# Short TensorE products in parts of 32 output partitions, compact near levels in HGRN2, and the sample attention's parts moved, in a hybrid decoder step on eight cores

## The diff under test

- HGRN2, `level_product` and `take_level`: for levels 0 to 5, whose blocks are at most 32 positions, only the four diagonal stretches (32 keys by 16 queries) are computed, each to its own 32 output partitions, and kept side by side in a compact tile `near` of 128 by 4 by 16. Masks are compacted once. At level 6 four copies move `near` into `att`, which is set to zero once ahead of all steps.
- HGRN2 `outputs`, and attention's `weigh` for groups 0 and 1: each product is made as four products of 32 output partitions. `score` of group 1 is made as two of 64.
- Behind the last attention step: the low halves of the weights come from VectorE instead of GpSimd; ScalarE's weight work of a step comes ahead of the sample's parts; the parts start one step later, the last ones two, so that this stretch has two steps more; loads of the sample's keys and values are issued later and spread; the split of `o_a` is made in the attention phase instead of the finish phase.

```diff
--- before.py
+++ after.py
@@ -732,6 +732,10 @@
         att = past_c[0][:, 0:2 * P].rearrange("p (c t) -> p c t", c=4)
+        near = past_c[0][:, 2 * P:2 * P + CH // 8].rearrange("p (c t) -> p c t", c=4)
+        NEAR_LEVELS, STRETCHES = 6, [(slice(32 * j, 32 * j + 32), slice(16 * j, 16 * j + 16)) for j in range(4)]
+        near_level, near_diag = sb("near_level", [P, NEAR_LEVELS, 16], U32), sb("near_diag", [P, 16])
         k_out = log_f
@@ -739,6 +743,7 @@
         l_ps = [x[:, 0:2 * P].rearrange("p (c t) -> p c t", c=4) for x in l_banks]
+        near_ps = [x[:, 0:CH // 8].rearrange("p (c t) -> p c t", c=4) for x in l_banks]
         kd_ps = bank("kd")[:, :].rearrange("p (c t) -> p c t", c=4)
@@ -1019,7 +1024,8 @@
-        wide_level = lambda n, l: not sample(n) and l >= 6
+        near_level_of = lambda n, l: not sample(n) and l < NEAR_LEVELS
+        wide_level = lambda n, l: not sample(n) and l >= NEAR_LEVELS
         level_blocks = lambda l: [(slice(at, at + (1 << l) // 2), slice(at // 2 + (1 << l) // 4, at // 2 + (1 << l) // 2)) for at in range(0, P, 1 << l)]
@@ -1032,6 +1038,14 @@
             w, m = chunk(n), chunk_q(n)
+            if near_level_of(n, l):
+                for c in range(4):
+                    for keys_at, queries_at in STRETCHES:
+                        x = (x_sb[l % 2] if l else keys(n))[:, c * P + keys_at.start:c * P + keys_at.stop]
+                        y = x[:, 1::2] if l else q_of(n)[:, c * m + queries_at.start:c * m + queries_at.stop]
+                        mm = pe.matmul(near_ps[l % 2][keys_at, c, :], x, y, start=True, stop=True, skip_group_check=True)
+                mm.then_inc(s["l_done"], 1)
+                return
             if wide_level(n, l):
@@ -1063,6 +1077,9 @@
+        OUT_PARTS = [slice(32 * a, 32 * a + 32) for a in range(4)]
         def outputs(pe, n):
@@ -1073,9 +1090,13 @@
             for c in range(4):
-                o = o_ps[:, c * m:(c + 1) * m]
-                pe.matmul(o, v_in[n % 2][0:w, c, :], att[0:w, c, 0:m], start=True, stop=False)
-                mm = pe.matmul(o, s0[:, c, :] if sample(n) else state_of(n, c), q_in[:, c * m:(c + 1) * m], start=False, stop=True)
+                before_chunk = s0[:, c, :] if sample(n) else state_of(n, c)
+                for out_at in OUT_PARTS:
+                    pe.matmul(o_ps[out_at, c * m:(c + 1) * m], v_in[n % 2][0:w, c, out_at], att[0:w, c, 0:m], start=True, stop=False,
+                              skip_group_check=True)
+                for out_at in OUT_PARTS:
+                    mm = pe.matmul(o_ps[out_at, c * m:(c + 1) * m], before_chunk[:, out_at], q_in[:, c * m:(c + 1) * m], start=False, stop=True,
+                                   skip_group_check=True)
             mm.then_inc(s["o_done"], 1)
@@ -1220,8 +1241,21 @@
             w, m = chunk(n), chunk_q(n)
+            if near_level_of(n, l):
+                src = near_ps[l % 2]
+                if l == 0:
+                    dve.tensor_tensor(near, src, near_diag[:, :].unsqueeze(1).broadcast_to([P, 4, 16]), ALU.mult).then_inc(s["pred_done"], 1)
+                else:
+                    dve.wait_ge(s["pred_done"], 8 * n + l)
+                    dve.sem_inc(s["seen"], 1)
+                    dve.copy_predicated(near, near_level[:, l:l + 1, :].broadcast_to([P, 4, 16]), src).then_inc(s["pred_done"], 1)
+                return
             if wide_level(n, l):
                 dve.wait_ge(s["pred_done"], 8 * n + l)
+                if l == NEAR_LEVELS:
+                    wait(dve, s["o_done"], n)
+                    for keys_at, queries_at in STRETCHES:
+                        dve.tensor_copy(att[keys_at, :, queries_at], near[keys_at, :, :])
                 for keys_at, queries_at in level_blocks(l):
@@ -1281,6 +1315,7 @@
                     past_scan(dve, n + 2)
+            dve.memset(att, 0.0)
             wait_stored(dve, t["projected"])
@@ -1305,6 +1340,11 @@
                     dve.wait_ge(const_in, 96)
+                    for keys_at, queries_at in STRETCHES:
+                        dve.tensor_copy(near_level[keys_at, :, :], level[keys_at, 0:NEAR_LEVELS, queries_at])
+                        last = dve.tensor_copy(near_diag[keys_at, :], diag[keys_at, queries_at])
+                    last.then_inc(s["near_set"], 1)
+                    dve.wait_ge(s["near_set"], 1)
                 for r in range(1, L + 1):
@@ -1549,7 +1589,7 @@
         PARTS = [("S", c) for c in range(4)] + [("T", r) for r in range(4)] + [("W", r) for r in range(4)] + [("O", 0)]
-        PART_AT = {x: STEPS + i // 2 for i, x in enumerate(PARTS)}
+        PART_AT = {x: STEPS + 1 + i // 2 + (x[0] in "WO") for i, x in enumerate(PARTS)}
         parts_at = lambda T: [x for x in PARTS if PART_AT[x] == T]
@@ -1625,7 +1665,9 @@
                 elif g == 1:
-                    mm = pe.matmul(s_ps[h][:, 0:2 * P], qT[1][part, i:NW:2], kT[1][part, i:CH:2], start=True, stop=True)
+                    for u, half in HALVES:
+                        mm = pe.matmul(s_ps[h][half, 0:2 * P], qT[1][part, i + 2 * half.start:i + 2 * half.stop:2][:, 0:P // 2], kT[1][part, i:CH:2],
+                                       start=True, stop=True, skip_group_check=True)
                 else:
@@ -1654,14 +1696,12 @@
                                        probsT[:, 2 * h + a, W * q:W * q + W], v_sb[2][:, r, h, :], start=True, stop=True, skip_group_check=True)
-                elif g == 1:
-                    for b in range(nb):
-                        mm = pe.matmul(o_ps(T)[:, h * (HD + 1):(h + 1) * (HD + 1)], probsT[:, nb * h + b, :], v_sb[1][:, 2 * i + b, h, :],
-                                       start=(b == 0), stop=(b == nb - 1))
                 else:
                     for b in range(nb):
-                        for u, half in HALVES:
-                            mm = pe.matmul(o_ps(T)[half, h * (HD + 1):(h + 1) * (HD + 1)], probsT[:, nb * h + b, half], v_sb[0][:, 2 * i + u + b, h, :],
+                        for a in range(4):
+                            part = slice(W * a, W * (a + 1))
+                            block = 2 * i + b if g == 1 else 2 * i + a // 2 + b
+                            mm = pe.matmul(o_ps(T)[part, h * (HD + 1):(h + 1) * (HD + 1)], probsT[:, nb * h + b, part], v_sb[g][:, block, h, :],
                                            start=(b == 0), stop=(b == nb - 1), skip_group_check=True)
@@ -1810,6 +1850,7 @@
         t["o_b_split"] = [(s["o_hi_done"], 1), (s["o_lo_done"], 1)]
+        t["o_a_split"] = [(s["o_a_hi_done"], 1), (s["o_a_lo_done"], 1)]
         t["keys_left"] = [(kv_out[g], 16 * PAIRS) for g in range(G)]
@@ -1876,6 +1917,11 @@
                     act.copy(t["o_hi"][1], t["o_b"][:, :, :]).then_inc(s["o_hi_done"], 1)
+                if T >= STEPS:
+                    scalar_events(act, T)
+                if T == LAST - 1:
+                    wait_stored(act, t["o_a_done"])
+                    act.copy(t["o_hi"][0], t["o_a"][:, :, :]).then_inc(s["o_a_hi_done"], 1)
                 for kind, r in parts_at(T):
@@ -1885,8 +1931,6 @@
                     weights_of_groups(act, n)
-                if T >= STEPS:
-                    scalar_events(act, T)
             weights_high(act, TILES + 2)
@@ -2009,6 +2053,8 @@
                     largest(dve, T)
+                if T >= STEPS:
+                    late_weights_low(dve, T)
                 if T == STEPS:
@@ -2033,6 +2079,12 @@
                     compare_groups(dve, n)
+                if T == LAST - 1:
+                    dve.wait_ge(s["o_a_hi_done"], 1)
+                    dve.tensor_tensor(t["o_lo"][0][:, :, :], t["o_a"][:, :, :], t["o_hi"][0].bitcast(F32), ALU.subtract) \
+                       .then_inc(s["o_a_lo_done"], 1)
+            dve.wait_ge(s["w_lo_done"], TILES + 2 - W_SLOTS)
+            weights_low(dve, TILES + 2)
@@ -2048,8 +2100,15 @@
             for kind, x in events(T):
+                if kind == "weights" and T < STEPS:
+                    weights_low(pool, x)
+        def late_weights_low(dve, T):
+            for kind, x in events(T):
                 if kind == "weights":
-                    weights_low(pool, x)
+                    wait(dve, s["w_lo_done"], x - W_SLOTS)
+                    weights_low(dve, x)
@@ -2080,7 +2139,6 @@
                     sample_queries(pool)
-            weights_low(pool, TILES + 2)
@@ -2165,6 +2223,8 @@
+        VALUE_PARTS_AT = {1: (0,), 2: (1,), 3: (2,), 4: (3, 4)}
         def tiles_of_sync(sp, T):
@@ -2182,8 +2242,9 @@
                     tiles_of_sync(sp, T)
-                for n in at_step(T, stored_at):
-                    load_rows(sp, n)
+                if T < STEPS:
+                    for n in at_step(T, stored_at):
+                        load_rows(sp, n)
                 if 0 < T <= STEPS:
@@ -2196,14 +2257,16 @@
                     load_sample_keys(sp, 1)
+                if T == STEPS - 1:
                     load_sample_keys(sp, 2)
-                if T == STEPS - 1:
```

(21 more changed lines are left out.)

## What the kernel has to compute

```
h = rmsnorm(x, norm_gain) * (1 + scale[:, None]) + shift[:, None]
qa, ka, va, za, qb, fb, ib, zb, ga, gb = split(h @ w_in)          # 1024 -> 9216 columns
# branch A: 3 groups (window, dilation) = (128,1), (512,4), (2048,16), 8 heads x 64 each
s = einsum(q, k) * ATTN_SCALE - slopes * dist ; masked softmax ; o = p @ v
o_a = sum over groups of softmax(lse) * o ;  branch_a = (o_a * silu(za)) @ w_ba
# branch B (HGRN2), 4 heads, chunks of the positions:
b = cumsum(log_f) ; o_inter = (q * exp(b)) @ state
att[t, s] = sum_f q[t, f] * k[s, f] * exp(b[t, f] - b[s, f])  for s <= t
o_intra = att @ v ; state = exp(b_last) * state + (k * exp(b_last - b))^T @ v
branch_b = (rmsnorm(o_b, o_gain) * silu(zb)) @ w_bb
y = x + gate * ((sigmoid(ga) * branch_a + sigmoid(gb) * branch_b) @ w_out)
```

## Baseline

| | before |
|---|---|
| median of the runs (lowest to highest), us | 827.49 (827.49 to 829.22) |
| the profiled execution, us | 830.85 |
| span of its slowest core, us | 829.1 |
| spans of the eight cores, us | 818.8 to 829.1 |
| PE busy, us (share) | 737.7 (89%) |
| DVE / ACT / POOL busy, us | 330.0 / 368.3 / 269.2 |
| HBM traffic, MB | 123.85 |

### Its profile

The page is one execution under the profiler, slowest core; times in us unless marked ns, Lnnn a source line. Parts: engine busy times, 40 slices in busy tenths (PEclk is TensorE's granted clock), DMA queues, the critical chain, the costliest instruction groups (busy, mean ns, idle before and its releaser), DMA issues. The chain is left out here.

```text
span 829.1 us, 13675 instructions; the slowest of 8 cores (818.8 to 829.1 us)
## 1 busy us (share of the span) xinstructions
PE 737.7 (89%) x5315; PEld 670.4 (81%) x5315; DVE 330.0 (40%) x738; ACT 368.3 (44%) x738; POOL 269.2 (32%) x176
## 2 busy tenths in 40 slices
PE   0578899999999899998999989999989899768898
PEld 0257778799999899998999979979879798557898
DVE  0348667001011344377676212333343534412474
ACT  1336655311113545444435335656656564423551
POOL 0304541310114522355346112233323234315433
PEclk9999999999999899999999979999999999879899
DMA  8944431471245756624232137365454744895781
GB/s 250 281 140 136 141 108 63 151 255 57 67 128 165 229 160 186 186 80 124 61 107 74 53 96 205 74 154 146 143 156 108 189 123 136 218 293 164 236 283 53
DMA packets 101432, 123.85 MB, mean 149 GB/s; under 512 B 26984, under 2 KB 76456, under 8 KB 101112
## 3 DMA queue, kind: packets, MB, share of 16 engines
q1 hardware_dynamic: 100792, 122.84, 50.5%
q10 hardware_dynamic: 576, 0.14, 0.1%
HBM read 98.47 MB, written 24.48 MB: 148 GB/s over the span
## 5 line engine op out<-in xcount | busy, mean ns | idle before, releaser
L1599 PE MATMUL attention_u<-h_hi,w_hi 128*128 128x264 f32 (+3 forms) x416 | 132.9, 319 | 19.0 <-POOL w_lo L2040 16.3
L2040 POOL TENSOR_TENSOR w_lo<-w_raw,w_hi 128x1024 fp32r<-128x1024 f32 x36 | 85.8, 2389 | 187.0 <-ACT w_hi L1768 187.0
L1600 PE MATMUL attention_u<-h_lo,w_hi 128*128 128x264 f32 (+3 forms) x416 | 126.5, 304 | 0.0
L1601 PE MATMUL attention_u<-h_hi,w_lo 128*128 128x264 f32 (+3 forms) x416 | 126.4, 304 | 0.0
L1599 PEld LDWEIGHTS attention_u<-h_hi,w_hi 128*128 128x128 f32 x416 | 81.5, 196 | 32.8 <-issue 25.6
L850 PE MATMUL hgrn_u<-h_hi,w_hi 128*128 128x344 f32 (+3 forms) x288 | 96.8, 336 | 0.0
L852 PE MATMUL hgrn_u<-h_hi,w_lo 128*128 128x344 f32 (+3 forms) x288 | 89.0, 309 | 0.0
L851 PE MATMUL hgrn_u<-h_lo,w_hi 128*128 128x344 f32 (+3 forms) x288 | 89.0, 309 | 0.0
L1600 PEld LDWEIGHTS attention_u<-h_lo,w_hi 128*128 128x128 f32 x416 | 81.7, 196 | 0.0
L1601 PEld LDWEIGHTS attention_u<-h_hi,w_lo 128*128 128x128 f32 x416 | 81.5, 196 | 0.0
L573 POOL TENSOR_TENSOR w_lo<-w_raw,w_hi 128x1024 fp32r<-128x1024 f32 x15 | 36.0, 2398 | 119.0 <-ACT w_hi L500 119.0
(11 more groups left out here) (264 smaller groups left out, 1564.5 us busy)
## 6 DMA issues: line engine op xcount, KB each, us to landing
w_raw<-in_w_qkv SPq DMA_DIRECT2D x36, 512.0 KB, 4.8
project_x<-in_xT SPq DMA_DIRECT2D x8, 1032.0 KB, 8.5
project_before_h<-in_w_ada SPq DMA_DIRECT2D x4, 2048.0 KB, 18.1
w_raw<-in_w_g SPq DMA_DIRECT2D x16, 512.0 KB, 4.9
w_raw<-in_w_b SPq DMA_DIRECT2D x12, 512.0 KB, 4.3
scratch_i_rows<-project_parts SPq DMA_DIRECT2D x16, 256.0 KB, 3.7
project_w_gate<-in_w_ada SPq DMA_DIRECT2D x2, 2048.0 KB, 10.9
hgrn_past_v<-scratch_i_rows SPq DMA_DIRECT2D x16, 256.0 KB, 3.3
```

The source lines that it names most:

```text
L1599: pe.matmul(to, w_hi[b][:, k, :], h_hi[:, k, c], start=(k == 0), stop=False)
L1600: pe.matmul(to, w_hi[b][:, k, :], h_lo[:, k, c], start=False, stop=False)
L1601: mm = pe.matmul(to, w_lo[b][:, k, :], h_hi[:, k, c], start=False, stop=(k == KD - 1))
L2040: pool.tensor_tensor(w_lo[b][:, :, :], w_raw[b][:, :, :], w_hi[b][:, :, :].bitcast(F32), ALU.subtract).then_inc(s["w_lo_done"], 1)
```

## Measured

New time over old: 0.9863, so faster.

| | before | after |
|---|---|---|
| median (lowest to highest), us | 827.49 (827.16 to 829.22) | 816.97 (816.16 to 818.85) |
| span of the slowest core in the profiled execution, us | 829.1 | 815.7 |
| PE busy, us | 737.7 | 717.4 |

The ratio of after to before is 0.9863, 95% interval 0.9841 to 0.9884: 9.6 to 13.2 us less.

The account below looks back on a forecast made before the run. TensorE, busy 89% of the span, was taken to bound the kernel; 9 us from short products and net 7 us behind attention's last step sum to 16 us: 827.5 - 16 = 811.5 us, range 803 to 820.

Parts of the forecast that it names:

- Step 1: HGRN2 levels and attention: TensorE, busy 89% of the span with projection eighths always ready, shows removed time nearly in full.
- 2.5 us back: HGRN2 and attention: 9 us kept of 11.5, for more waits on VectorE's queries and added masks and copies.
- Step 2: HGRN2 and attention: overlapping parts cost 18 ns against 105 ns for undivided instructions; short products together give 11.5 us.
- 6.5 us for the 24 levels: HGRN2 near levels: 32 instructions of 16 columns replace eight of 64; a level falls from 0.85 to about 0.58 us.
- The outputs' 2.5 us: HGRN2 outputs: 64 instructions instead of 16 in four steps give 2 us, the sample's about 0.5 us.
- attention's 2.5 us: Attention: group 1's eight steps in parts give 2.0 us, its scores perhaps 0.5 us, group 0 nothing.
- Step 3: Behind attention's last step: 5 us from low weights, 3 us from the earlier split, 1 us given back; net 7 us.
- 1 us for all that this stretch might give back: Behind attention's last step: later keys and two added steps may return 1 us, as transfers are dense there.
- the 3 us that the prediction gave this step: Behind attention's last step: making the split of o_a earlier gives 3 us of TensorE's 3.6 us wait.

## Looking back

### Why the prediction was right in its range, and wrong behind attention's last step

The kernel went from 827.49 to 816.97 us. The prediction said 811.5 us, 803 to 820: 9 us from TensorE's short products in HGRN2 and attention, 7 us from the stretch of the late gates and the sample. The kernel is faster, clear of the interval, but by 1.4% only.

**Main cause.** The gain is TensorE time of short products. Cut into parts of 32 output partitions, which overlap, eight instructions of 128 by 128 with 65 columns went from 0.84 to 0.59 us as 32 instructions, and a near level from 1.10 to 0.45 us. By the stages of the traces HGRN2's levels fell from 136.7 to 128.4 us and attention from 218.5 to 215.9, together 10.9 us, where all the stages from the first level on fell by 12.6 (the median time of the kernel by 10.5). Of the levels' 8.3 us, 6.8 are the products': so much lies between cores that ran the whole stage at full clock (135.2 and 128.3 us). Each part alone bears this out, again at full clock: the compact near levels alone took 3.4 us off the levels' stage, the outputs in parts alone 3.3. In attention the four traces with its short products have a mean 1.5 us below the four without, and the two groups do not overlap (215.5 to 216.6, 217.0 to 218.5).

**A second cause, smaller and in no step of the prediction: the clock.** In the levels' stage seven of the eight cores of before had a stretch at half clock (1.2 GHz), which cost 1.5 us (136.7 against 135.2); in after one core had one. With the outputs and attention in parts and all else as before, no core had one there; with the compact levels alone three had one near the end of the stage. So the better clock comes with the change, above all with the outputs in parts, but the runs do not show how, and the prediction had no term for it.

The Trainium skill, TensorEngine Tiling (Array Packing), Key Properties, says that different tiles of the array load weights and multiply in parallel; the trace agrees, with 19 ns from start to start for an instruction of 128 by 32 and 64 columns whose own duration is 224 ns. The same section says that "Changing tiling mode (not just tile) drains the TensorE"; no run isolates a drain. What the projection eighths (eighth parts of a weight tile, the large undivided products between the small ones) occupied around the parts, on cores at full clock, fits it: 83.1 us in the kernel before, 85.1 with 24 level products in parts, 83.5 with the five groups of outputs in parts, which is 0.08 us for each group in either case. That it is a drain, and not something else that comes with the parts, is not shown.

**Step 1, TensorE bounds these stages, so its time shows nearly in full: right for the outputs, wrong at the near levels.** The outputs' products wait for nothing: they gave up 3.9 us and 3.3 showed, and most of the rest went to the projection eighths around them. The near levels gave up 11.2 us (20.2 to 9.0, start to start) and the stage got 3.4 at full clock: TensorE's idle time there grew from 5.3 to 10.4 us, mostly waits for VectorE's scaled queries, and the eighths around the products took 2.5 us more. Attention's products gave up 2.6 us, of which 1.5 show between the means of the traces. The prediction kept 2.5 us back for all of this, and some 9 went. Part of the near levels' waits is made by the change itself: in the first step eight copies for the compact masks, 1.8 us long, stand on VectorE ahead of level 1, and TensorE waits 1.3 us there.

**Step 2, the prices of the parts: the near level was mis-sized.** The prediction took 18 ns for an instruction whatever its columns, and 6.5 us for the 24 levels. An instruction of 16 columns took 12 ns, so the term was 11.2 us. The outputs' 2.5 us were 3.9, attention's 2.5 us were 2.6 (12.0 to 9.8 for weighing, 0.4 for the scores). That makes 17.7 us given up where the prediction summed 11.5. Too small a gain and too small a return cancelled: 9 us were forecast, and the products brought 6.8 in HGRN2 and about 1.5 in attention. That the sum came out near is luck.

**Step 3, the last stretch gives 7 us: wrong, it gave 1.8.** With its changes alone on the kernel before it gave 1.4. The waits that the prediction named did shrink as it said: for low weights from 11.6 to 6.0 us (mean of eight cores), where it had said 5 us less, and for the split of o_a from 3.6 to 1.4. VectorE made low weights in 1.22 us where GpSimd took 2.4. The Trainium skill, GPSIMD Engine Reference, section 3.1, gives a ratio of 1.96 between the two engines for an addition of two f32 operands, and the trace agrees with it for this subtraction. But two other waits grew by 7 us together, where the prediction had put 1 us for all that this stretch might give back:

- In front of the products of the sample's values, from 0.5 to 5.4 us. The loads were moved later, and the last stand in SyncE's program behind a store that waits for a gate tile. They were issued at 733.45 us and TensorE went on at 741.60. With the loads one step earlier this wait was 1.1 us and the kernel took 814.05 us, some 2.8 us less. So the stretch is not bound by its transfers alone: 2.6 us moved to a wait for exponentials, the rest was gained.
- For the first merges of the finish, from 1.5 to 3.6 us. The finish's own weights are loaded only when the last gate tile is done, and its first sigmoid stands on ScalarE behind the first of them. These rows are the last gate's copy and the first final weight on ScalarE, in the kernel before:

```profile
770.10 0.38 ACT L1784 COPY attention_sq<-attention_u 128x264 f32<-128x264 f32 x1 [1.59 <-PE attention_u L1601]
...
778.21 1.05 ACT L170 CAST final_hi<-final_raw 128x1024 fp32r<-128x1024 f32 x1 [4.51 <-DMA final_raw<-in_w_br]
779.16 0.64 ACT L2271 ACTIVATE finish_gates<-finish_gates 128x528 f32<-128x528 f32 x1
```

and on the same core in the kernel after:

```profile
752.27 0.38 ACT L1824 COPY attention_sq<-attention_u 128x264 f32<-128x264 f32 x1 [1.59 <-PE attention_u L1641]
...
761.14 1.04 ACT L170 CAST final_hi<-final_raw 128x1024 fp32r<-128x1024 f32 x1 [5.27 <-DMA final_raw<-in_w_br]
762.10 0.64 ACT L2334 ACTIVATE finish_gates<-finish_gates 128x528 f32<-128x528 f32 x1
```

From the last gate's copy to the first sigmoid it is 9.1 us before and 9.8 after on this core, 9.1 and 8.9 on the mean of the eight, whenever TensorE has its o_a. The reading that fits is that TensorE has its split earlier behind the last gate and meets the merges that much too soon: 3.6 and 1.5 us of waits before, 1.4 and 3.6 after, and the finish takes 58.9 and 59.0 us. With the split put back late the kernel took 817.93 us, about 1 us more and not clear of the measurement, against the 3 us that the prediction gave this step; in that run the wait for the split was 2.5 us and that for the merges 3.3, hardly less than 3.6, so the trade of one wait for the other is argued from these rows and not shown.

**The range.** The forecast was 5.5 us too low, mostly by the last stretch, taken 5 us too large. The range held because it reached 8.5 us to either side, because the errors of the short products cancelled, and because the clock gave 1.5 us that it had not counted.

### What to carry to other kernels

Products with 16 to 65 moving columns were worth cutting into parts of 32 output partitions here, the four of them issued one after another, where TensorE had other work ready around them; where each product waits for a chain on other engines, expect a good part back as waits (here 5.1 of 11.2 us), and some in the undivided products around them (2.5 us). Before a difference of 1 or 2 us is put down to the code, compare the granted clock of the stage core by core. When a wait is shortened at the end of a kernel, follow what the next wait is anchored to: here transfers that start at the last gate, and loads that stand behind a waiting store in one engine's program. Loads moved later for the sake of others should be checked against every wait that precedes them in the program of the engine that issues them.

### What the runs showed of the hardware that was not expected

- In four overlapping parts, an instruction (half an f32 product) with 128 contraction rows and 32 output partitions takes 19 ns from start to start with 64 columns in the levels (15 to 18 in the outputs) and 12 ns with 16. The undivided instruction of 128 output partitions and 64 columns takes 105 ns: four parts of 19 ns together take 76 ns for the same numbers.
- On cores at full clock the undivided projection products around the 24 divided groups of the levels took 2.0 us more in all (83.1 to 85.1), around the five divided groups of the outputs 0.4 us more (83.5): about 0.08 us a group. No run says why.
- A stretch at half clock near the end of the levels' stage cost 1.5 us (136.7 against 135.2). Seven of eight cores had it in the kernel before, none with the outputs and attention in parts. TensorE had been busy throughout the 5 us ahead of it on the core shown above, and on one that kept its clock too.
- The 128 by 64 parts of group 0 (two at a time) took about 43 ns each, 87 ns for a pair; in four parts of 19 ns the same product takes 76 ns, so the second halving gave little.
